# A value projection in products of 512 weight columns instead of 256, two units instead of four

## The chip, the cores and the metric

The kernel runs on one core of one Trainium2 chip. The metric is the device time of one execution in microseconds. The engines are TensorE (PE, with its weight loads PEld), VectorE (DVE), ScalarE (ACT), GpSimd (POOL, unused here but for start-up) and SyncE (SP), which issues the transfers of the weight stream. They run side by side and wait for one another by semaphores.

## The reference, cut to what matters

The reference is a stack of two transformer-like blocks on 256 tokens of width 1024, all in float32. The first block runs over a context and a latent sequence, two layers deep. Each of its mixers projects the normalised tokens `h`, among others into the keys, queries and values of a gated linear attention (`kg`, `qg`, `vg`), and it needs a running sum of log gates:

```python
GLA_HEADS = 4
GLA_DV = D_MODEL // GLA_HEADS           # 256, so vg has 1024 columns

def _mem_parts(pm, p):
    k, v, kg, vg, glr = _split(pm, MEM_SPLITS)
    ...
    gf, gb = _gla_log_gates(glr, p['gla_w_a2'], p['gla_b_a'])
    return k, v, _heads(kg, GLA_HEADS), _heads(vg, GLA_HEADS), gf, gb

def _gla_scan(q, k, v, logg, s0):
    ...
        b = jnp.cumsum(gc, axis=2)
        rel = jnp.where(lower, b[:, :, :, None, :] - b[:, :, None, :, :], -jnp.inf)
        a = jnp.einsum('bhid,bhjd,bhijd->bhij', qc, kc, jnp.exp(rel))
        o = jnp.einsum('bhid,bhde->bhie', qc * jnp.exp(b), s) + jnp.einsum('bhij,bhje->bhie', a, vc)
```

What the change touches is `vg = h @ w_vg`: 256 tokens by 1024 inputs by 1024 columns, done four times: layer 0 over the context, layer 0 over the latent sequence, layer 1 over the context (here only the memory is needed) and layer 1 over the latent sequence. These are called the first to fourth pass.

## The kernel before, in words

All dense weights come as one stream of *loads*. A load is 8 tiles of 128x128, 512 KB (`TILES = 8`). There are three slots for loads (`SLOTS = 3`). Each load goes through a relay:

- SP fetches load m into `w_raw` once the low part of load m-3 has been made (lines 442 to 447).
- ACT copies it in two halves, rounded, into `w_hi` (`split_to`, lines 1041 to 1053).
- DVE subtracts and gets `w_lo` (`lows`, lines 1619 to 1625).
- PE multiplies. Each product is done as three: high by high, high by low and low by high (L492 to L494 for most weights; L520, L522, L523 for the token-major ones). It waits for `lo_ready` at the first tile of each load.

The value products are *token-major*: the tokens are the stationary operand, the weights are moved through. One unit makes 256 of the 1024 columns, for two token tiles (tt = 0, 1), each in a PSUM bank of its own, over 8 steps k. A step takes 2 weight tiles and gives 6 products, so a load lasts 4 steps, and a unit takes 2 loads and 48 products. PE finishes the first bank three products ahead of the second. There are four banks `lin`.

ACT moves each finished bank into `VG` (line 1282). Its lead on the high parts hangs on this: `arrived(tiles)` (lines 1055 to 1063) adds the tiles of a result to its count, and makes high parts up to the load two beyond the one that holds the last tile counted, before it waits for the result. `moved` (lines 1065 to 1068), after the evacuation, goes on to the load two beyond the next tile. `w_used` guards the slots.

DVE has no part in the value products but the low parts. It accounts for units with `evac(k)`, which makes low parts up to the load that lies one beyond the unit's last one, and `scans` (line 1900) puts these calls between the eight running sums (L1910): after the sums h = 0 and h = 2 of each direction d. The first sum of a direction comes behind a product over four heads (L1905) and waits for ACT's logarithm. After the scans `gla` (line 1915) starts with the differences of the first level (L1933, L1934), ACT takes the exponential (L1335), DVE multiplies (L1948, L1949), PE multiplies (L735, L741). PE has units of other weights ("fill", the gates r and gg) in front of each such step. In the third pass the units run in `gla_memory`, and the scans are followed by the `hat` differences (L1888).

## Time and profile before

| | |
|---|---|
| timed runs | 3128.35, 3130.93, 3135.98 us, median 3130.93 |
| profiled execution | span 3131.0 us (the page gives no other time for it) |
| PE busy | 2893.9 us, 92% |
| PEld busy | 2742.6 us, 88% |
| DVE busy | 2204.3 us, 70% |
| ACT busy | 1515.2 us, 48% |
| mean granted PE clock | 0.952 of full speed |

Products overlap in their pipeline, so the duration of one (0.28 us) is longer than the distance at which the next one starts; the distance between start times is what counts. A row of a timeline gives start, duration, engine, line and operation; brackets at its end give the idle time in front of it and what ended this. "x2" means that several instructions are merged in a row, and the time is that from the first one's start to the last one's end.

### The profile page before, as it was taken

The numbers are of one execution on the slowest core, as the hardware profiler recorded it, in microseconds if no ns is written. First come the engines' busy times: TensorE is split into PE (matmuls) and PEld (weight loads), VectorE is DVE, ScalarE is ACT, GpSimd is POOL, SyncE is SP. The second block draws the span as 40 slices with busy tenths as digits, with TensorE's granted clock in tenths as the row PEclk, the third lists the DMA queues.
The fourth block names the chain that finished last, engine by engine and source line by source line (L and its number), as shares of the span: only waits on it lengthen the run. The fifth ranks groups of instructions, "written<-read, shape, count | busy, mean of one in ns | idle before, by whom it ended". The sixth has DMA issues, their size and how long they took to land.

```text
span 3131.0 us, 56569 instructions
## 1 busy us (share of the span) xinstructions
PE 2893.9 (92%) x21460; PEld 2742.6 (88%) x21460; DVE 2204.3 (70%) x3787; ACT 1515.2 (48%) x3106; POOL 0.2 (0%) x4
## 2 busy tenths in 40 slices
PE   8998989899899999989988899898999889998998
PEld 7998889799889878989978898788998779986998
DVE  6876677577789877866657898867666665565655
ACT  3544345444555434545555553454554455445554
POOL 0000000000000000000000000000000000000000
PEclk8999989899999989989989999898999899998999
DMA  7443434388543233435533423335453325541455
GB/s 258 145 151 98 132 124 153 120 278 266 190 145 118 95 107 125 150 111 178 182 99 117 145 88 102 108 122 186 150 180 115 108 81 183 169 141 35 162 182 167
DMA packets 123166, 451.11 MB, mean 144 GB/s; under 512 B 13728, under 2 KB 15776, under 8 KB 122192
## 3 DMA queue, kind: packets, MB, share of 16 engines
q1 hardware_dynamic: 108704, 393.35, 38.6%
q10 hardware_dynamic: 14256, 54.86, 5.1%
q8 instruction: 149, 2.44, 0.3%
q14 instruction: 57, 0.47, 0.1%
HBM read 447.10 MB, written 1.05 MB: 143 GB/s over the span
## 4 chain that ended last, share of the span: by engine, by line
PE 65%; DVE 23%; ACT 6%; DMA 3%; issue 3%; SPq 0%; ACTq 0%; DVEq 0%
PE lin L492 16%; PE lin L493 15%; PE lin L494 15%; DVE w_lo L1623 5%; DVE arena L1800 5%; PE lin L542 2%; PE aux L605 2%; ACT w_hi L1053 2%; DVE rstd L1648 2%; PE aux L741 1%; PE aux L670 1%; PE aux L596 1%; PE aux L649 1%; PE lin L505 1%; DMA w_raw<-in_stream 1%
## 5 line engine op out<-in xcount | busy, mean ns | idle before, releaser
L1623 DVE TENSOR_TENSOR w_lo<-w_raw,w_hi 128x1024 fp32r<-128x1024 f32 x720 | 875.9, 1223 | 380.1 <-ACT w_hi L1053 374.3
L492 PE MATMUL lin<-h_hi,w_hi 128*128 128x256 f32 x3584 | 1038.5, 290 | 36.5 <-DVE w_lo L1623 33.8
L493 PE MATMUL lin<-h_lo,w_hi 128*128 128x256 f32 x3584 | 1024.0, 286 | 0.0
L494 PE MATMUL lin<-h_hi,w_lo 128*128 128x256 f32 x3584 | 1023.3, 286 | 0.0
L1053 ACT ACTIVATE w_hi<-w_raw 128x512 fp32r<-128x512 f32 x1446 | 827.5, 623 | 148.3 <-PE lin L492 89.0
L492 PEld LDWEIGHTS lin<-h_hi,w_hi 128*128 128x128 f32 x3584 | 698.3, 195 | 48.1 <-issue 23.6
L493 PEld LDWEIGHTS lin<-h_lo,w_hi 128*128 128x128 f32 x3584 | 698.8, 195 | 0.4
L494 PEld LDWEIGHTS lin<-h_hi,w_lo 128*128 128x128 f32 x3584 | 697.8, 195 | 0.0
L492 PE MATMUL lin<-s_hi,w_hi 128*128 128x256 f32 x1392 | 407.0, 292 | 10.6 <-DVE w_lo L1623 7.2
L493 PE MATMUL lin<-s_lo,w_hi 128*128 128x256 f32 x1392 | 400.2, 287 | 0.0
L494 PE MATMUL lin<-s_hi,w_lo 128*128 128x256 f32 x1392 | 399.9, 287 | 0.0
L1800 DVE SCALAR_TENSOR_TENSOR arena<-arena,vec 128x256 f32<-128x256 f32 x720 | 291.0, 488 | 0.0
L492 PEld LDWEIGHTS lin<-s_hi,w_hi 128*128 128x128 f32 x1392 | 273.5, 196 | 18.3 <-issue 9.5
L493 PEld LDWEIGHTS lin<-s_lo,w_hi 128*128 128x128 f32 x1392 | 274.1, 197 | 0.8 <-issue 0.5
L494 PEld LDWEIGHTS lin<-s_hi,w_lo 128*128 128x128 f32 x1392 | 273.7, 197 | 0.0
L542 PEld LDWEIGHTS lin<-cvec,a_raw 128*128 128x128 f32 x928 | 119.1, 206 | 11.5 <-DMA a_raw<-in_ada 8.8
L1648 DVE RECIPROCAL rstd<-std 128x256 f32<-128x256 f32 (+1 forms) x34 | 59.4, 1748 | 96.4 <-ACT std L1082 96.4
L542 PE MATMUL lin<-cvec,a_raw 128*128 128x2 f32 x928 | 116.9, 257 | 7.2 <-DMA a_raw<-in_ada 7.2
L1201 ACT ACTIVATE gate_buf<-lin 128x256 f32<-128x256 f32 x110 | 42.2, 384 | 162.6 <-PE lin L494 136.3
L520 PE MATMUL lin<-w_hi,h_hi 128*128 128x256 f32 x320 | 94.6, 296 | 17.5 <-DVE w_lo L1623 17.3
L1203 ACT ACTIVATE y_buf<-lin 128x256 f32<-128x256 f32 x110 | 42.0, 382 | 132.4 <-PE lin L494 132.4
L505 PE MATMUL lin<-h_hi,w_hi 128*128 128x256 f32 x256 | 78.3, 306 | 22.5 <-DVE h_lo L1670 12.3
(270 smaller groups left out, 3965.9 us busy)
## 6 DMA issues: line engine op xcount, KB each, us to landing
w_raw<-in_stream SPq DMA_DIRECT2D x723, 512.0 KB, 3.4
a_raw<-in_ada ACTq DMA_DIRECT2D x58, 512.0 KB, 3.4
arena<-in_rows ACTq DMA_DIRECT2D x38, 512.0 KB, 5.5
arena<-in_first SPq DMA_DIRECT2D x2, 2048.0 KB, 19.4
X<-in_tokens SPq DMA_DIRECT2D x2, 1024.0 KB, 14.4
s_f<-in_ada SPq DMA_DIRECT2D x4, 512.0 KB, 10.6
arena<-in_ada SPq DMA_DIRECT2D x4, 512.0 KB, 17.4
arena<-in_const ACTq DMA_DIRECT2D x1, 1856.0 KB, 8.7
```

What stands on the lines that cost most here:

```text
L492: used(pe.matmul(o, whi, hi[:, k, :], start=k == 0, stop=False), first)
L493: pe.matmul(o, whi, lo[:, k, :], start=False, stop=False)
L494: mm = pe.matmul(o, wlo, hi[:, k, :], start=False, stop=k == kcs - 1)
L505: mm = pe.matmul(o[:, 0:S], whi, h_hi[:, k, :], start=k == 0, stop=False)
L520: mm = pe.matmul(o[:, 0:2 * P], xhi, whi, start=k == 0, stop=False)
L542: mm = pe.matmul(o[:, 0:2], w[:, k, :], cvec[:, k, :], start=k == 0, stop=k == KC - 1)
L605: mm = pe.matmul(aux[1][:, 0:S], c1("mean1024"), squares[:, k, :], start=k == 0, stop=k == KC - 1)
L1053: act.activation(w_hi[:, slot, part], w_raw[:, slot, part], ACT.Copy).then_inc(sems["hi_ready"], 1)
L1201: moved(act.activation(gate_buf[:, c % 2, :], o[:, 0:S], ACT.Silu))
L1623: dve.tensor_tensor(w_lo[:, m % SLOTS, :], w_raw[:, m % SLOTS, :], w_hi[:, m % SLOTS, :].bitcast(F32), ALU.subtract).then_inc(sems["lo_rea ...
L1648: step(dve.reciprocal(r, std[0:rows, slot, :]))
L1800: dve.scalar_tensor_tensor(CV[:, c, :], YP[:, c, tap:tap + S], v1(l, "conv_w", c * TAPS + tap), CV[:, c, :], ALU.mult, ALU.add).then_inc(s ...
```

## The change

The number of tiles of a step, so far fixed at 2, becomes a parameter, and the value projection of the linear attention takes 4 (the attention's own values keep 2). A unit then makes 512 columns and fills its two banks; there are two units in place of four, each with 4 loads and again 48 products. ACT counts 16 tiles for a bank instead of 8 and moves 128x512. DVE's calls between the scans go from four to two, after the first scan of each direction. The stream's order of tiles follows.

```diff
+VG_TILES = 4
+VG_UNITS = [("vg", c) for c in range(GH * GDV // (VG_TILES * P))]
+MEMORY_UNITS = [("kg", 2), ("kg", 3)] + VG_UNITS
...
-            def token_major():
-
-                banks = [bank(), bank()]
+            def token_major(tiles=2):
+
+                banks, cols = [bank(), bank()], tiles * P
                 for k in range(KC):
-                    whi, wlo, first = weight(2)
+                    whi, wlo, first = weight(tiles)
...
-                        mm = pe.matmul(o[:, 0:2 * P], xhi, whi, start=k == 0, stop=False)
+                        mm = pe.matmul(o[:, 0:cols], xhi, whi, start=k == 0, stop=False)
...
+                    cols = VG_TILES * P
                     for tt in range(QT):
-                        o = arrived()
-                        moved(act.activation(VG[:, tt, 2 * P * c:2 * P * (c + 1)], o[:, 0:2 * P], ACT.Copy))
+                        o = arrived(VG_TILES * KC // QT)
+                        moved(act.activation(VG[:, tt, cols * c:cols * (c + 1)], o[:, 0:cols], ACT.Copy))
...
-                        if beside and h % 2 == 0:
-                            beside(2 * d + h // 2)
+                        if beside and h == 0:
+                            beside(d)
...
-                    scans(lambda c: unit(l, ("vg", c)))
+                    scans(lambda c: unit(l, VG_UNITS[c]))
```

On ACT, in the first pass, from the first value unit on, this stands before (with what each waits for; L1282 evacuates a bank, two L1053 make the high part of a load):

```order
115 L1282 ACTIVATE arena<-lin3 128x256 [waits lin_done]
116 L1053 ACTIVATE w_hi<-w_raw 128x512 [waits landed0]
117 L1053 ACTIVATE w_hi<-w_raw 128x512
118 L1282 ACTIVATE arena<-lin0 128x256 [waits lin_done]
119 L1053 ACTIVATE w_hi<-w_raw 128x512 [waits landed1]
120 L1053 ACTIVATE w_hi<-w_raw 128x512
121 L1282 ACTIVATE arena<-lin1 128x256 [waits lin_done]
```

and this after it (the evacuation is now L1285, the high part L1055):

```order
115 L1055 ACTIVATE w_hi<-w_raw 128x512 [waits w_used,landed0]
116 L1055 ACTIVATE w_hi<-w_raw 128x512
117 L1285 ACTIVATE arena<-lin3 128x512 [waits lin_done]
118 L1055 ACTIVATE w_hi<-w_raw 128x512 [waits landed1]
119 L1055 ACTIVATE w_hi<-w_raw 128x512
120 L1055 ACTIVATE w_hi<-w_raw 128x512 [waits w_used,landed2]
121 L1055 ACTIVATE w_hi<-w_raw 128x512
122 L1285 ACTIVATE arena<-lin0 128x512 [waits lin_done]
```

The high part of the unit's fourth load moved ahead of the first evacuation, and two high parts now stand between the first and the second evacuation of a unit.

On DVE, at the same place, the product in front of the scans (L1905), the scans (L1910) and the low parts (L1623) are before:

```order
L1905 SCALAR_TENSOR_TENSOR arena<-arena 128x1024
L1910 SCALAR_TENSOR_TENSOR arena<-arena 128x256
L1623 TENSOR_TENSOR w_lo<-w_raw,w_hi 128x1024
L1910 SCALAR_TENSOR_TENSOR arena<-arena 128x256 x2
L1623 TENSOR_TENSOR w_lo<-w_raw,w_hi 128x1024 x2
L1910 SCALAR_TENSOR_TENSOR arena<-arena 128x256
L1905 SCALAR_TENSOR_TENSOR arena<-arena 128x1024
L1910 SCALAR_TENSOR_TENSOR arena<-arena 128x256
L1623 TENSOR_TENSOR w_lo<-w_raw,w_hi 128x1024 x2
L1910 SCALAR_TENSOR_TENSOR arena<-arena 128x256 x2
L1623 TENSOR_TENSOR w_lo<-w_raw,w_hi 128x1024 x2
L1910 SCALAR_TENSOR_TENSOR arena<-arena 128x256
```

and after (L1908, L1913 and L1626; L1936 is the first level difference):

```order
L1908 SCALAR_TENSOR_TENSOR arena<-arena 128x1024
L1913 SCALAR_TENSOR_TENSOR arena<-arena 128x256
L1626 TENSOR_TENSOR w_lo<-w_raw,w_hi 128x1024 x3
L1913 SCALAR_TENSOR_TENSOR arena<-arena 128x256 x3
L1908 SCALAR_TENSOR_TENSOR arena<-arena 128x1024
L1913 SCALAR_TENSOR_TENSOR arena<-arena 128x256
L1626 TENSOR_TENSOR w_lo<-w_raw,w_hi 128x1024 x4
L1913 SCALAR_TENSOR_TENSOR arena<-arena 128x256 x3
L1936 TENSOR_TENSOR arena<-arena 128x4x128
```

The low parts, seven as before, now stand in two runs of three and four, and three scans stand behind each run.

## Rows read from the trace of the kernel before

**Rows 1.** Page, head and busy time: us, share of the span, instructions.

```profile
span 3131.0 us, 56569 instructions
PE 2893.9 (92%) x21460; PEld 2742.6 (88%) x21460; DVE 2204.3 (70%) x3787; ACT 1515.2 (48%) x3106; POOL 0.2 (0%) x4
```

**Rows 2.** Page, the chain that ended last, by engine.

```profile
PE 65%; DVE 23%; ACT 6%; DMA 3%; issue 3%; SPq 0%; ACTq 0%; DVEq 0%
```

**Rows 3.** Groups by line and shape: busy us, mean ns | idle before, releaser.

```profile
L520 PE MATMUL lin<-w_hi,h_hi 128*128 128x256 f32 x320 | 94.6, 296 | 17.5 <-DVE w_lo L1623 17.3 <-ACT arena L1282 0.2
...
L1282 ACT ACTIVATE arena<-lin 128x256 f32<-128x256 f32 x32 | 12.1, 377 | 46.8 <-PE lin L523 46.8
...
L1298 ACT ACTIVATE arena<-lin 128x512 f32<-128x512 f32 x8 | 4.8, 597 | 14.9 <-PE lin L581 14.9
```

**Rows 4.** Timeline of PE, second pass: start us, duration us, instruction [idle before].

```profile
915.98 0.28 PE L520 MATMUL lin<-w_hi,h_hi 128*128 128x256 f32 x1
...
928.02 0.39 PE L520 MATMUL lin<-w_hi,h_hi 128*128 128x256 f32 x1 [3.24 <-DVE w_lo L1623]
928.24 0.28 PE L522 MATMUL lin<-w_lo,h_hi 128*128 128x256 f32 x1
928.36 0.28 PE L523 MATMUL lin<-w_hi,h_lo 128*128 128x256 f32 x1
```

**Rows 5.** Timeline of PE, third pass: plain float32 products of 256 columns.

```profile
1648.14 3.62 PE L596 MATMUL aux<-X,const 128*128 128x256 f32 x16
```

**Rows 6.** Timeline of ACT, second pass.

```profile
930.83 0.38 ACT L1282 ACTIVATE arena<-lin 128x256 f32<-128x256 f32 x1 [3.61 <-PE lin L523]
931.11 1.14 ACT L1053 ACTIVATE w_hi<-w_raw 128x512 fp32r<-128x512 f32 x2
...
942.88 0.38 ACT L1282 ACTIVATE arena<-lin 128x256 f32<-128x256 f32 x1 [3.55 <-PE lin L523]
```

**Rows 7.** Timeline of DVE, second pass.

```profile
926.77 1.20 DVE L1623 TENSOR_TENSOR w_lo<-w_raw,w_hi 128x1024 fp32r<-128x1024 f32 x1
...
932.29 1.22 DVE L1623 TENSOR_TENSOR w_lo<-w_raw,w_hi 128x1024 fp32r<-128x1024 f32 x1 [2.02 <-ACT w_hi L1053]
...
934.03 1.20 DVE L1905 SCALAR_TENSOR_TENSOR arena<-arena 128x1024 f32<-128x1024 f32 x1
...
939.19 1.26 DVE L1910 TENSOR_TENSOR_SCAN arena<-arena 128x256 f32<-128x256 f32 x2
...
944.33 1.23 DVE L1623 TENSOR_TENSOR w_lo<-w_raw,w_hi 128x1024 fp32r<-128x1024 f32 x1 [2.76 <-ACT w_hi L1053]
945.48 0.68 DVE L1910 TENSOR_TENSOR_SCAN arena<-arena 128x256 f32<-128x256 f32 x1
946.19 0.69 DVE L1933 TENSOR_TENSOR arena<-arena 128x512 f32<-128x512 f32 x1
```

**Rows 8.** Timeline of PE, second pass, behind the first gate unit.

```profile
949.96 1.29 PE L735 MATMUL aux<-arena 128*128 128x128 f32 x6 [3.88 <-DVE arena L1949]
```

**Rows 9.** First pass: timeline of PE and ACT, then the window from 144 to 148.

```profile
145.50 0.41 PE L522 MATMUL lin<-w_lo,h_hi 128*128 128x256 f32 x1
145.71 0.41 PE L523 MATMUL lin<-w_hi,h_lo 128*128 128x256 f32 x1
...
148.09 0.39 ACT L1282 ACTIVATE arena<-lin 128x256 f32<-128x256 f32 x1 [4.96 <-PE lin L523]
...
144.00:148.00 4.00, 4.00 (x22) 4.00 (x23) 2.17 (x3) 0.00 (x0) 0.00 (x0) 0.60 0.52 160
```

**Rows 10.** Timeline of DVE behind the scans, first, third and fourth pass.

```profile
163.45 0.69 DVE L1933 TENSOR_TENSOR arena<-arena 128x512 f32<-128x512 f32 x1
...
1651.29 2.36 DVE L1888 TENSOR_TENSOR s_f<-arena 128x1024 f32<-128x1024 f32 x2
...
1785.22 0.69 DVE L1933 TENSOR_TENSOR arena<-arena 128x512 f32<-128x512 f32 x1
```

**Rows 11.** Page, transfers: queue, count, KB each, median us from issue to landing.

```profile
w_raw<-in_stream SPq DMA_DIRECT2D x723, 512.0 KB, 3.4
```

More of the change, by code:

```diff
@@ L183 @@
 STATE_UNITS = [(kind, 2 * d + k) for d in range(2) for kind in ("kt", "st") for k in range(2)]
-MEMORY_UNITS = [("kg", 2), ("kg", 3)] + [("vg", c) for c in range(GH)]
+VG_TILES = 4
+VG_UNITS = [("vg", c) for c in range(GH * GDV // (VG_TILES * P))]
+MEMORY_UNITS = [("kg", 2), ("kg", 3)] + VG_UNITS
 def gla_steps(l, s):
@@ L511, in dense_together @@
                             done(mm)
-            def token_major():
-                banks = [bank(), bank()]
+            def token_major(tiles=2):
+                banks, cols = [bank(), bank()], tiles * P
                 for k in range(KC):
-                    whi, wlo, first = weight(2)
+                    whi, wlo, first = weight(tiles)
                     for tt, o in enumerate(banks):
                         xhi, xlo = h_hi[:, k, tt * P:(tt + 1) * P], h_lo[:, k, tt * P:(tt + 1) * P]
-                        mm = pe.matmul(o[:, 0:2 * P], xhi, whi, start=k == 0, stop=False)
+                        mm = pe.matmul(o[:, 0:cols], xhi, whi, start=k == 0, stop=False)
                         used(mm, first and tt == 0)
-                        pe.matmul(o[:, 0:2 * P], xhi, wlo, start=False, stop=False)
-                        mm = pe.matmul(o[:, 0:2 * P], xlo, whi, start=False, stop=k == KC - 1)
+                        pe.matmul(o[:, 0:cols], xhi, wlo, start=False, stop=False)
+                        mm = pe.matmul(o[:, 0:cols], xlo, whi, start=False, stop=k == KC - 1)
                         if k == KC - 1:
@@ L563, in unit @@
                 elif kind == "vg":
-                    token_major()
+                    token_major(VG_TILES)
                 elif kind == "kt":
@@ L859, in _ @@
                         dense(h_hi, h_lo)
-                    for c in range(GH):
-                        unit(l, s, ("vg", c))
+                    for u in VG_UNITS:
+                        unit(l, s, u)
                     gla(l, s)
@@ L1456, in _ @@
                     act.activation(small[:, 1, 14:15], c1("alpha")[:, 1:2], ACT.Exp)
-                    for c in range(GH):
-                        unit(l, ("vg", c))
+                    for u in VG_UNITS:
+                        unit(l, u)
                     gla(l, s)
@@ L1989, in gla_memory @@
                 evac(4 + len(MEMORY_UNITS[:2]))
-                scans(lambda c: unit(l, MEMORY_UNITS[2:][c]))
+                scans(lambda c: unit(l, VG_UNITS[c]))
                 dve.wait_ge(sems["x_ready"], n.at("x_ready"))
@@ L2124, in _ @@
                     convolve(l, next(pieces), y0)
-                    scans(lambda c: unit(l, ("vg", c)))
+                    scans(lambda c: unit(l, VG_UNITS[c]))
                     gla(l, s)
@@ L2363, in first_stack_tiles @@
         chunks = {"go": tiles(w["w_gla_o"]), "r": tiles(r), "gg": tiles(g_gla), "gc": tiles(g_conv), "kt": none, "st": none,
-                  "vg": [token_tiles(vg[:, j * 2 * P:(j + 1) * 2 * P]) for j in range(GH)]}
+                  "vg": [token_tiles(vg[:, j * VG_TILES * P:(j + 1) * VG_TILES * P]) for j in range(len(VG_UNITS))]}
         def unit(kind, c):
```

## The prediction

> **What bounds the kernel now.** I read the page first. The profiled execution spans 3131.0 us, against a median of 3130.93 us over the three timed runs, so the sum below is made against 3131.0 and moves over to the median unchanged. TensorE (PE) is busy 2893.9 us of it, 92% [rows 1], and the chain that ended last runs 65% over PE and 23% over VectorE (DVE) [rows 2]. From that alone a cheaper product would look like time saved. So I went next to the groups of instructions: the value products of this change (L520, with L522 and L523) come 320 times a line. 64 of each line belong to the attention's values, which keep two tiles; 256 of each, 768 in all, are changed. In front of L520 the engine sat idle for 17.5 us, nearly all of it for a low part w_lo from DVE [rows 3]. The third view is the timeline of each engine where the products run. The value products run four times, once in each of the four passes, and each time the same picture comes. I take the second pass, near 928 us, as the model.
>
> The reader is to see a relay in it. Each load holds 8 weight tiles. ScalarE (ACT) makes its high part in two pieces (L1053), DVE its low part (L1623), PE uses both. There are three slots. Call the loads of the value projection 1 to 8; load 9 is the next one, for the first gate unit. PE has used up 1 to 3 and stands idle 3.24 us until load 4 is ready at 928.02 [rows 4]; what it waits for is the low part that DVE starts at 926.77 [rows 7]. After that PE nearly never waits until 943. DVE mixes low parts with eight scans, and once these are done it starts the level differences (L1933) at 946.19 [rows 7]. PE's next non-fill work, L735 at 949.96, waits 3.88 us for DVE [rows 8]. So the end of this stretch is set by DVE, and its last low part (944.33) is set by ACT, whose evacuation at 942.88 waited for PE [rows 6, 7]. That is a loop through all three engines, and it is what the change alters.
>
> **The change part by part.**
>
> (a) *Products.* 768 products of 256 columns become 384 of 512, and 384 weight loads into the array go. Consecutive products of 256 columns start 0.12 us apart [rows 4]. No row shows 512 columns of this type. The bounds: twice the present distance, 0.24 us; and the bare columns, where 0.213 us is twice 256 columns at 2.4 GHz. The nearest row is the plain float32 product of 256 columns, which passes the columns twice: 16 take 3.62 us with the last one's 0.38, so (3.62 − 0.38)/15 = 0.216 us [rows 5]. I take 0.216. PE then issues 768 × 0.12 − 384 × 0.216 = 92.2 − 82.9 = 9.2 us less, 0 to 10.3 over the bounds. This is the whole possible gain, and it only counts where PE is what is waited for.
>
> (b) *Evacuations.* 32 of 256 columns at 377 ns become 16 of 512, for which the nearest row is the one for the state, 597 ns [rows 3]. The following instruction starts 0.28 us after a short one [rows 6]; I take 0.50 after a long one. ACT has idle time here, but one long evacuation stands directly in the loop above: +0.22 us each time.
>
> (c) *When the high parts are made.* This is the main term. ACT makes high parts only in step with evacuations: before waiting for a result it may go up to the load that is two beyond the last tile of that half unit, and further ones come after the evacuation. A unit used to hold two loads, so that when PE finished a unit, the first load of the next was already made. A unit now holds four loads and there are three slots. The order of ACT shows load 4 made ahead, then the first evacuation, and only then load 5. But the result arrives when PE has (nearly) finished load 4. PE has then nothing prepared: it must wait for evacuation, high part and low part, one after another. This comes twice a pass, before load 5 and before load 9.
>
> (d) *When the low parts are made.* DVE asks for low parts up to two loads past the unit it accounts for. Its first call (after the first scan) used to end with load 4; now it goes on to 5 and 6, and DVE sits there while three scans that were ready stand behind it. Its second call, after the scan number five, goes up to load 10 and leaves three scans behind load 10, where one stood before.
>
> *Working it out for the second pass.* Load 4 is ready at 928.02 as before, since DVE's own work sets that time. Before, the 21st product's result was picked up at 930.83 [rows 6]: 21 × 0.12 + 0.29. Now it is the 9th: 928.02 + 9 × 0.216 + 0.29 = 930.25, and PE has finished at 930.7. ACT starts the high part of load 5 at 930.75; a low part starts 1.18 us after that (931.11 to 932.29 [rows 6, 7]), at 931.93, and PE starts 1.25 us after the low part (926.77 to 928.02 [rows 4, 7]), at 933.18. PE idles 2.5 us where it did not before. DVE makes load 6 at 933.1 to 934.25, runs three scans at 0.60 (two take 1.26, one 0.68), then the 1.20 us product L1905 and one scan [rows 7], and reaches load 7 at 937.95, so PE has it at 939.2. PE needs 24 × 0.216 for loads 5 and 6 and is free at 938.36: 0.85 us idle. Loads 7 and 8: the result is picked up at 939.2 + 21 × 0.216 + 0.29 = 944.03 against 942.88 [rows 6]; the high part of load 9 starts at 944.53 and its low part at 945.71. Load 10's low part starts 1.14 later, 946.85; before, the differences began 1.86 us after such a start (944.33 to 946.19), and now two more scans lie between, so 946.85 + 1.86 + 1.20 = 949.91. Against 946.19 that is **3.7 us later**. PE has the fill product finished before and waits as before, so it is delayed by the same. The gain of PE is inside this number.
>
> The level steps behind it pass the work around PE, ACT and DVE, and all three have been moved together; I see no work there that could start without them, so I carry 3.7 through.
>
> *The other three passes.* In the first and the fourth pass PE ran partly at the lower clock level after its 3.2 us of idle: products there start 0.21 apart, the granted clock of that stretch is 0.60 [rows 9]. There the long product takes 0.427 and gains nothing by its width, but the result wanted is still nine long products instead of 21 short ones: picked up about 147.3 instead of 148.09 [rows 9], so 0.2 better than in the second pass, +3.5 us each (differences now at 163.45 and 1785.22 [rows 10]). The third pass (the memory pass) has hat differences (L1888, at 1651.29 [rows 10]) in place of level differences behind the scans; the same working gives +3.5. Sum: 3.7 + 3 × 3.5 = 14.2 us.
>
> At 0.24 us a product each pass adds 9 × 0.024 + 21 × 0.024 = 0.7 us, 2.9 in all. The transfer of a load takes 3.4 us from issue to landing [rows 11]; load 8 can be fetched when load 5's low part is made, 933.2, and is there at 936.6, before DVE reaches it at 939.1; so no transfer is on the path.
>
> (e) *Clock.* Two more idle stretches a pass (2.5 us each) and one of 0.85. Before, idles of 3.2 us left PE at the lower level for about 3.3 us in the first pass and not at all in the second [rows 4, 9]. Such a stretch costs 1.3 to 1.7 us of products, where PE is on the path. Bounds: nothing, and one for each of the eight new stalls, 8 × 1.65 = 13 us. I take 1.5 us. Forecast: 3131.0 + 14.2 + 1.5 = 3146.7, say **3147 us**, slower by 0.5%.
>
> The Trainium skill, page "TensorE: Matmul & The Clock Gate", section "A second HAM failure mode: psum-queue depth-cycling", tells of a kernel with products of 512 columns that goes round its PSUM banks, pauses shortly between groups and swings between the clock levels. That is this change's new pattern; rows of before show the swing after idles of 3.2 us only. By the page the clock term would lie near its upper bound; by the rows it is small.
>
> **The rivals.**
>
> *Product width wins* (faster). If ACT had a high part ready when a unit ends, the two new stalls would not exist, the scans would not be late, and (a) would count where PE is bound: at most 9.2 us, giving 3122. It needs the three slots to hold four loads' worth of lead. Against it stands the order, which has the high parts of loads 5 and 6 behind the evacuation. For it only the 92% of PE. It decides from the point at which load 5 is ready within 2.3 us less than worked out, about as PE finishes load 4.
>
> *The delay is made up later* (no change). DVE starts the levels 3.7 us late, but if the level steps of a pass are bound by PE's fill, and not by DVE, some fill could be done in the wait. Then only PE's own loss counts: two stalls of 2.5 and one of 0.85 less 2.3 saved are 3.5 us, and a waiting PE (3.88 us, [rows 8]) could swallow half of it: 4 × 1.7 = 7, giving 3138. Against it: the fill is placed by step, in front of the wait.
>
> *The clock* (slower still). Each new stall brings a stretch at the lower level, near the bound of (e): 3131 + 14 + 12 = 3157. For it: long idles in front of two of the three other places did so. Against it: the new ones are shorter.
>
> *The change doesn't do what it says.* The order shows 512 columns in L520 to L523's successors, one product per half unit and k; this is excluded.
>
> **How the numbers follow.** Main case, 3141 to 3153 by itself (pitch, small clock costs, half a microsecond a pass in my hand-offs): 0.72. Made up later, 3135 to 3140: 0.11. Clock, over 3153: 0.12. Width wins: 0.05. The range takes in most of the two neighbours: 3137 to 3157. 0.3% is 9.4 us, about what a measurement of this kernel can tell from none. Slower by over 0.3% (above 3140.3): 0.72 + 0.12, and a little of the second case, 0.85. Faster: the better half of the width case, 0.03. Same: 0.12.
>
> **What would show it.** Products of 512 columns 0.216 us apart, 0.24 if the width gains nothing. ACT idle before the first evacuation of each unit, and the high parts of two loads behind it in one run. PE idle about 2.5 us for w_lo twice a pass and under 1 us once; the idle before the value products grows from 17.5 us to about 17.5 + 4 × 3.4 = 31 less those that count at the gate unit behind. The first level differences of passes one, two and four start 3.5 to 3.7 us later after the first value product than now (30.2 us after it in the second pass: 915.98 to 946.19 [rows 4, 7]). The forecast is wrong if PE passes from load 4 to 5 without waiting, or if the differences are late but the end of the level steps is not.

## The result, and the profile after

The changed kernel took 3156.1 us (median of 4 runs, 3145.13 to 3165.68) against 3130.31 us for the kernel before in the same comparison: ratio 1.0074, 95% interval 1.0048 to 1.01. In a second comparison it took 3155.81 against 3130.84, ratio 1.0083 (1.0069 to 1.0097). It is slower by 25 to 26 us where 16 were forecast; the time lies inside the range, just under its upper end.

The page of the changed kernel, head, busy time and the first line of the chain, which answer to [rows 1, 2]:

```profile
span 3163.9 us, 55793 instructions
...
PE 2909.3 (92%) x21076; PEld 2734.5 (86%) x21076; DVE 2204.4 (70%) x3787; ACT 1515.0 (48%) x3090; POOL 0.2 (0%) x4
...
PE 66%; DVE 22%; ACT 6%; issue 3%; DMA 3%; ACTq 0%; DVEq 0%; SPq 0%
```

The view of the cores (span, mean granted clock):

```profile
core 0: 3163.9 us, clock 0.947
```

PE has 384 products fewer, as (a) said, and is nevertheless busy 15.4 us longer: the clock fell from 0.952 to 0.947 of full speed. DVE and ACT are busy as long as before. The profiled execution is 33 us longer than the one before, more than the 26 of the medians, since it is the longest of the four runs.

The groups (columns as in [rows 3]):

```profile
L522 PE MATMUL lin<-w_hi,h_hi 128*128 128x512 f32 (+1 forms) x192 | 74.2, 386 | 25.5 <-DVE w_lo L1626 25.4
...
L1285 ACT ACTIVATE arena<-lin 128x512 f32<-128x512 f32 x16 | 9.4, 590 | 49.5 <-PE lin L525 49.5
...
L494 PE MATMUL lin<-h_hi,w_hi 128*128 128x256 f32 x3584 | 1039.0, 290 | 44.9 <-DVE w_lo L1626 42.2
```

The line of the group L494 in the kernel before, for comparison:

```profile
L492 PE MATMUL lin<-h_hi,w_hi 128*128 128x256 f32 x3584 | 1038.5, 290 | 36.5 <-DVE w_lo L1623 33.8
```

The idle time in front of the value products grew from 17.5 to 25.5 us, that in front of the dense products, to which the gate unit behind them belongs, from 36.5 to 44.9: together 16.4 us more idle time, nearly all of it for w_lo.

The two waits that are new lie one in each group. The timeline of PE in the second pass, which answers to [rows 4]:

```profile
929.56 0.40 PE L522 MATMUL lin<-w_hi,h_hi 128*128 128x512 f32 x1
...
941.30 0.50 PE L522 MATMUL lin<-w_hi,h_hi 128*128 128x512 f32 x1 [3.39 <-DVE w_lo L1626]
...
943.14 0.63 PE L522 MATMUL lin<-w_hi,h_hi 128*128 128x512 f32 x1
943.57 0.63 PE L524 MATMUL lin<-w_lo,h_hi 128*128 128x512 f32 x1
944.00 0.63 PE L525 MATMUL lin<-w_hi,h_lo 128*128 128x512 f32 x1
...
947.70 0.48 PE L522 MATMUL lin<-w_hi,h_hi 128*128 128x512 f32 x1 [1.79 <-DVE w_lo L1626]
...
949.57 0.63 PE L524 MATMUL lin<-w_lo,h_hi 128*128 128x512 f32 x1
...
957.81 0.39 PE L524 MATMUL lin<-w_lo,h_hi 128*128 128x512 f32 x1
...
960.08 0.39 PE L525 MATMUL lin<-w_hi,h_lo 128*128 128x512 f32 x1
...
962.86 0.55 PE L494 MATMUL lin<-h_hi,w_hi 128*128 128x256 f32 x1 [2.40 <-DVE w_lo L1626]
...
969.42 1.87 PE L737 MATMUL aux<-arena 128*128 128x128 f32 x8 [1.96 <-DVE arena L1952]
```

Ahead of 941.30 is the old wait for load 4. The waits of 1.79 and 2.40 us are new: before load 5 and before load 9, the two places named. What the forecast did not have are the products between and behind them, which start 0.43 us apart: PE is at the lower of its two clock levels for 8 products from 942.34 to 945.90, for 8 more from 949.18 to 952.75, and for 15 of 256 columns from 962.86. At the full level ten steps from 957.81 to 960.08 are 0.227 us each. The windows over this stretch, of after and then of the same stretch of before (columns: stretch, its length, busy time and count of PE, PEld, DVE, ACT, POOL, granted clock, DMA share, GB/s):

```profile
928.00:967.00 39.00, 31.42 (x133) 25.56 (x132) 23.11 (x32) 20.37 (x32) 0.00 (x0) 0.87 0.38 124
```

```profile
915.00:950.00 35.00, 27.57 (x227) 26.99 (x225) 25.57 (x35) 22.68 (x39) 0.00 (x0) 1.00 0.45 152
```

The relay itself, first the timeline of ACT and then of DVE, after, second pass (to be held against [rows 6, 7]):

```profile
944.66 0.60 ACT L1285 ACTIVATE arena<-lin 128x512 f32<-128x512 f32 x1 [5.74 <-PE lin L525]
945.16 2.17 ACT L1055 ACTIVATE w_hi<-w_raw 128x512 fp32r<-128x512 f32 x4
...
959.83 0.60 ACT L1285 ACTIVATE arena<-lin 128x512 f32<-128x512 f32 x1 [6.24 <-PE lin L525]
```

```profile
946.33 2.36 DVE L1626 TENSOR_TENSOR w_lo<-w_raw,w_hi 128x1024 fp32r<-128x1024 f32 x2 [5.08 <-ACT w_hi L1055]
948.61 1.85 DVE L1913 TENSOR_TENSOR_SCAN arena<-arena 128x256 f32<-128x256 f32 x3
...
952.22 1.20 DVE L1626 TENSOR_TENSOR w_lo<-w_raw,w_hi 128x1024 fp32r<-128x1024 f32 x1
...
961.49 2.36 DVE L1626 TENSOR_TENSOR w_lo<-w_raw,w_hi 128x1024 fp32r<-128x1024 f32 x2 [6.65 <-ACT w_hi L1055]
963.77 1.85 DVE L1913 TENSOR_TENSOR_SCAN arena<-arena 128x256 f32<-128x256 f32 x3
965.65 0.69 DVE L1936 TENSOR_TENSOR arena<-arena 128x512 f32<-128x512 f32 x1
```

ACT stands 5.74 us before the evacuation with slots whose high part it could make, and afterwards makes two loads' high parts in one go; DVE waits 5.08 us for them while three scans are behind it in its queue. All this is the picture of steps (c) and (d). From the first value product (929.56) to the first differences (965.65) it is 36.1 us, against 30.2 before.

### The profile page after: what moved, and what is told of

It reads as the page before. It is cut to its first block, busy times and chain, and to the rows that moved or that the text cites. A ratio compares the mean times of both kernels' runs of the same rounds, so it can differ in the third digit from the quotient of the medians.

```text
span 3163.9 us, 55793 instructions
## 1 busy us (share of the span) xinstructions
PE 2909.3 (92%) x21076; PEld 2734.5 (86%) x21076; DVE 2204.4 (70%) x3787; ACT 1515.0 (48%) x3090; POOL 0.2 (0%) x4
## 4 chain that ended last, share of the span: by engine, by line
PE 66%; DVE 22%; ACT 6%; issue 3%; DMA 3%; ACTq 0%; DVEq 0%; SPq 0%
PE lin L494 15%; PE lin L495 15%; PE lin L496 15%; DVE w_lo L1626 5%; DVE arena L1803 5%; PE lin L544 3%; PE aux L607 2%; ACT w_hi L1055 2%; DVE rstd L1651 2%; PE aux L743 1%; DMA w_raw<-in_stream 1%; PE aux L598 1%; PE aux L672 1%; PE aux L651 1%; PE lin L507 1%
## 5 line engine op out<-in xcount | busy, mean ns | idle before, releaser
L1626 DVE TENSOR_TENSOR w_lo<-w_raw,w_hi 128x1024 fp32r<-128x1024 f32 x720 | 874.4, 1222 | 403.2 <-ACT w_hi L1055 397.7
L494 PE MATMUL lin<-h_hi,w_hi 128*128 128x256 f32 x3584 | 1039.0, 290 | 44.9 <-DVE w_lo L1626 42.2
L1055 ACT ACTIVATE w_hi<-w_raw 128x512 fp32r<-128x512 f32 x1446 | 826.5, 623 | 163.7 <-PE lin L494 89.2
L494 PEld LDWEIGHTS lin<-h_hi,w_hi 128*128 128x128 f32 x3584 | 698.6, 195 | 58.3 <-issue 31.6
L494 PE MATMUL lin<-s_hi,w_hi 128*128 128x256 f32 x1392 | 408.2, 293 | 11.9 <-DVE w_lo L1626 8.4
L494 PEld LDWEIGHTS lin<-s_hi,w_hi 128*128 128x128 f32 x1392 | 274.5, 197 | 20.3 <-issue 9.8
L544 PEld LDWEIGHTS lin<-cvec,a_raw 128*128 128x128 f32 x928 | 119.6, 207 | 13.6 <-DMA a_raw<-in_ada 10.9
L522 PE MATMUL lin<-w_hi,h_hi 128*128 128x512 f32 (+1 forms) x192 | 74.2, 386 | 25.5 <-DVE w_lo L1626 25.4
## 6 DMA issues: line engine op xcount, KB each, us to landing
arena<-in_ada SPq DMA_DIRECT2D x4, 512.0 KB, 17.3
```

The lines of the kernel that those rows point to most:

```text
L494: used(pe.matmul(o, whi, hi[:, k, :], start=k == 0, stop=False), first)
L522: mm = pe.matmul(o[:, 0:cols], xhi, whi, start=k == 0, stop=False)
L544: mm = pe.matmul(o[:, 0:2], w[:, k, :], cvec[:, k, :], start=k == 0, stop=k == KC - 1)
L1055: act.activation(w_hi[:, slot, part], w_raw[:, slot, part], ACT.Copy).then_inc(sems["hi_ready"], 1)
L1626: dve.tensor_tensor(w_lo[:, m % SLOTS, :], w_raw[:, m % SLOTS, :], w_hi[:, m % SLOTS, :].bitcast(F32), ALU.subtract).then_inc(sems["lo_rea ...
```

## The experiments

To place a gain or a loss I measured in each trace the same four stretches, from the first value product of a pass to the first differences behind its scans (in before 131.90 to 163.45, 915.98 to 946.19, 1619.68 to 1651.29, 1753.52 to 1785.22). "Inside" is their sum, and "outside" the rest of the span, whose instructions are the same in all kernels but the one with fills at the levels. "Slow" counts, over the whole trace, the stretches of over 1 us in which products start 0.21 us (256 columns) or 0.43 us (512) apart. "Time" is the median of the timed runs less that of the kernel before in the same comparison.

| kernel | time | ratio (95%) | the four stretches | inside | outside | slow |
|---|---|---|---|---|---|---|
| before | 0 | | 31.5, 30.2, 31.6, 31.7 | 125.1 | 3005.9 | 33 |
| changed | +25.8 | 1.0074 (1.0048 to 1.0100) | 34.7, 36.1, 36.7, 36.4 | 143.9 | 3020.0 | 42 |
| `again`: the same | +25.0 | 1.0083 (1.0069 to 1.0097) | 37.1, 36.1, 36.8, 35.0 | 144.9 | 3010.8 | 38 |
| `lead` | +17.3 | 1.0054 (1.0039 to 1.0069) | 32.8, 31.9, 33.2, 32.6 | 130.5 | 3015.4 | 37 |
| `dve` | +19.9 | 1.0061 (1.0047 to 1.0075) | 35.3, 35.3, 34.0, 33.5 | 138.1 | 3014.0 | 37 |
| `both` | +2.1 | 1.0012 (1.0001 to 1.0023) | 29.6, 30.8, 30.8, 30.6 | 121.8 | 3007.9 | 32 |
| `warm` | +18.0 | 1.0056 (1.0043 to 1.0069) | 37.1, 37.1, 36.7, 37.1 | 147.9 | 2999.0 | 33 |
| `warm5` | +20.6 | 1.0073 (1.0054 to 1.0091) | 35.9, 35.5, 36.7, 34.9 | 143.1 | 3003.3 | 38 |
| `narrow` | +28.9 | 1.0087 (1.0074 to 1.0100) | 35.4, 37.0, 37.2, 36.8 | 146.5 | 3021.2 | 43 |
| `bothnarrow` | +6.6 | 1.0021 (1.0012 to 1.0029) | 31.8, 31.9, 31.2, 31.1 | 125.9 | 3006.3 | 35 |
| `bothwarm` | +13.7 | 1.0036 (1.0023 to 1.0049) | 30.9, 30.8, 30.8, 30.8 | 123.2 | 3020.6 | 35 |
| `bothwarm6` | -6.4 | 0.9978 (0.9962 to 0.9993) | 29.5, 29.6, 29.2, 29.6 | 117.9 | 3007.2 | 32 |
| `bothwarm6g` | +0.8 | 1.0005 (0.9993 to 1.0016) | 30.1, 29.6, 29.2, 29.3 | 118.1 | 3022.4 | 30 |
| `beforewarm6` | -2.5 | 0.9989 (0.9978 to 1.0001) | 30.2, 30.2, 30.1, 30.2 | 120.7 | 3008.4 | 29 |

Inside repeats well (143.9 and 144.9 for the same kernel), outside does not (3020.0 and 3010.8). So for inside one trace tells something, and for outside only the medians do. Part of outside is plainly chance: up to the first value product nothing is changed, and yet this first stretch takes 131.9 us in the trace of before, the shortest of all, and 131.9 to 136.1 over the fourteen traces.

The timed runs say something of the clock too, since each has its own span and mean granted clock. At the lower level PE has half its clock, so span × (1 − clock) is what a run has lost against one wholly at the full level; it is at most that, as the lower level costs nothing while PE is idle. The rest, span × clock, holds the relay, the products and the fills. This is an estimate. The means, less those of the kernel before in the same comparison (17, 16 or 29 runs), in us, with standard errors:

| kernel | runs | span × clock | span × (1 − clock) |
|---|---|---|---|
| `again` | 5 | +13.2 ± 1.5 | +12.2 ± 2.1 |
| `lead` | 6 | +5.4 ± 1.8 | +10.8 ± 3.4 |
| `dve` | 5 | +5.6 ± 1.5 | +13.8 ± 3.0 |
| `both` | 12 | -3.9 ± 1.4 | +7.3 ± 2.3 |
| `warm` | 5 | +17.0 ± 1.6 | 0.0 ± 2.1 |
| `warm5` | 6 | +13.3 ± 1.5 | +9.2 ± 3.0 |
| `narrow` | 5 | +12.5 ± 2.2 | +16.3 ± 3.2 |
| `bothnarrow` | 11 | +1.1 ± 1.2 | +4.6 ± 1.5 |
| `bothwarm` | 5 | +3.5 ± 2.7 | +7.9 ± 3.1 |
| `bothwarm6` | 12 | +1.3 ± 1.3 | -7.8 ± 2.1 |
| `bothwarm6g` | 12 | +6.8 ± 1.2 | -4.8 ± 1.4 |
| `beforewarm6` | 12 | -0.3 ± 1.0 | -1.6 ± 1.5 |

The 13.2 of `again` stands beside a forecast of 14.2 for the relay, and the 12.2 beside one of 1.5 for the clock.

### The relay: ACT's lead and DVE's order

My theory was that the loss comes from the two orders, (c) and (d); the rivals were the clock and the long product itself. First the changed kernel once more, for its spread.

> The changed kernel once more, unaltered, so that more of its runs and a second trace stand beside runs of the kernel before on one chip. The relay theory (ACT's high parts and DVE's scans are late behind each value unit) says 3 to 4 us a pass at the value products, some 14 us in all, and the first trace shows about that there; its span is 33 us longer than before, so some 18 us came in elsewhere. Theory A, chance in the clock: the second trace has the same 3 to 4 us at the value products and a different amount elsewhere, and the runs spread over 15 us or more. Theory B, a fixed cost elsewhere: the second trace shows the same extra stretches at the same places (most of all between 700 and 900 us and between 1700 and 1950 us), and the median stays at +22 to +26 us.

It repeated, 3155.81 us (3149.44 to 3160.89).

`lead` gives ACT back the high part of the next load before it waits for a result:

```diff
-                        o = arrived(VG_TILES * KC // QT)
+                        o = arrived((3 * TILES, TILES)[tt])
```

> Only ACT's count is changed: it books 24 tiles for the first bank of a value unit and 8 for the second, in place of 16 and 16, and so makes the high part of load 5 (and 9) before it waits for the first bank. DVE's order stays as in the changed kernel. Relay theory: PE passes from load 4 to 5 without its stall of 2.5 us; DVE's three scans behind load 6 stay late, so PE waits about 1.9 us for load 7; the first level differences come about 1.6 us a pass later than in the kernel before instead of 3.7: about 8 us faster than the changed kernel. Rival, width: products of 512 columns themselves cost the time, by the clock or by another way: then it stays within 2 us of the changed kernel.

3148.16 us: 7.7 us less than `again` in time, and 14.4 less inside (144.9 to 130.5). The PE timeline of `lead` in the second pass, every wait in front of a load from 4 to 9:

```profile
935.90 0.50 PE L522 MATMUL lin<-w_hi,h_hi 128*128 128x512 f32 x1 [3.69 <-DVE w_lo L1626]
...
945.95 0.50 PE L522 MATMUL lin<-w_hi,h_hi 128*128 128x512 f32 x1 [1.59 <-DVE w_lo L1626]
```

The first is the old wait before load 4. The waits before load 5 and load 9 are gone; what remains is (d), the low part of load 7 that stands behind three scans, which makes 1.59 us of idle where the changed kernel's slow products hid it. No product of this pass is slow. The time followed only by half; outside this trace shows 4.6 more than `again`. By the split of the timed runs 5.4 us are left of the relay's 13.2, where the expectation had 1.6 a pass, and nearly all of the clock's share stays (10.8 against 12.2).

`dve` gives DVE its finer mixture of scans and low parts back:

```diff
+            def value_lows(l, c):
+                if c % 2 == 0:
+                    lows(tile_at[n.at("lin_evac") + 2] // TILES + SLOTS - 3)
+                else:
+                    unit(l, VG_UNITS[c // 2])
...
-                        if beside and h == 0:
-                            beside(d)
+                        if beside and h % 2 == 0:
+                            beside(2 * d + h // 2)
...
-                scans(lambda c: unit(l, VG_UNITS[c]))
+                scans(lambda c: value_lows(l, c))
```

> Only DVE's order is changed: the low parts stand between the eight scans as in the kernel before (1, 2, 2, 2 behind the sums h = 0 and 2 of each direction) in place of 3 and 4. ACT stays as in the changed kernel. Relay theory: the stall of PE before loads 5 and 9 stays at about 2.5 us, the one of 0.85 before load 7 goes, and two scans less stand behind load 10: the differences come about 2.2 us a pass later than before instead of 3.7, some 5 to 6 us faster than the changed kernel. Rival, width: within 2 us of it.

3150.76 us, 5.1 less than `again`, and 6.8 less inside. In the second pass PE keeps both new waits, with slow products around them; what is saved are the scans behind the last low part. The timeline of PE:

```profile
942.42 0.47 PE L522 MATMUL lin<-w_hi,h_hi 128*128 128x512 f32 x1 [1.80 <-DVE w_lo L1626]
...
957.61 0.55 PE L494 MATMUL lin<-h_hi,w_hi 128*128 128x256 f32 x1 [2.40 <-DVE w_lo L1626]
```

`both` has the two edits together, and still the long products and long evacuations.

> Both edits together, with products of 512 columns kept. Relay theory: no stall before loads 5 and 9, 0.7 us before load 7, and the first differences 0.7 us a pass earlier than in the kernel before: 3 us faster than the kernel before (3126 to 3130), about 25 us faster than the changed kernel if everything it lost hangs on the relay, about 17 us if the part elsewhere stays. Rival, width: slower than the kernel before by 10 us or more.

3132.89 us over 12 runs: the loss is gone but for 2 us, and inside is 3.3 us better than before. The timelines of `both` in its second pass, PE, ACT and DVE:

```profile
924.51 0.50 PE L522 MATMUL lin<-w_hi,h_hi 128*128 128x512 f32 x1 [3.69 <-DVE w_lo L1626]
```

```profile
928.10 0.60 ACT L1285 ACTIVATE arena<-lin 128x512 f32<-128x512 f32 x1 [4.91 <-PE lin L525]
```

```profile
930.91 0.69 DVE L1920 TENSOR_TENSOR_SCAN arena<-arena 128x256 f32<-128x256 f32 x1
...
933.35 2.33 DVE L1626 TENSOR_TENSOR w_lo<-w_raw,w_hi 128x1024 fp32r<-128x1024 f32 x2
935.60 1.27 DVE L1920 TENSOR_TENSOR_SCAN arena<-arena 128x256 f32<-128x256 f32 x2
...
943.23 0.69 DVE L1943 TENSOR_TENSOR arena<-arena 128x512 f32<-128x512 f32 x1
```

After the old wait for load 4 (924.51) PE waits for no other load until the first level product, and one or two scans stand between low parts, not three. The evacuation still starts 3.59 us behind load 4, but nothing waits for it now. So the two orders together account for 23 of the 25 us of time and for all of the loss inside. Alone they give 14.4 and 6.8 inside, together 23.1; in time they give 7.7 and 5.1 alone and 22.9 together. The time is thus not the sum of the parts: while one of the causes stands, the other's repair is only half worth its size. By the split the rest goes with the clock: span × clock falls by 7.8, 7.6 and 17.1 us (`lead`, `dve`, `both` against `again`), and span × (1 − clock) hardly falls in the first two. Why it stays up there is open, and even `both` has 7.3 of it more than the kernel before.

### The width

`narrow` is the changed kernel, with two products of 256 columns for each of 512 in the steps k = 1 to 7; `bothnarrow` does the same to `both`. Only the form of the products differs.

```diff
-                        mm = pe.matmul(o[:, 0:cols], xhi, whi, start=k == 0, stop=False)
+                        for a in range(0, cols, 2 * P if k else cols):
+                            c = slice(a, a + 2 * P if k else cols)
+                            mm = pe.matmul(o[:, c], xhi, whi[:, c], start=k == 0, stop=False)
```

> The changed kernel with its units, evacuations and orders, but in steps k = 1 to 7 each product of 512 columns is two of 256 again (step 0 stays wide, so that the bank is opened once). Relay theory: all the loss stays, and 0.24 - 0.227 = 0.013 us for each of 84 products a pass comes on top where PE is waited for, at most 1.1 us a pass: 0 to 4 us slower than the changed kernel. Width theory (the long products themselves cost the time): it comes back to the kernel before, 20 us or more faster than the changed kernel.

> The kernel with both orders mended (ACT's lead and DVE's low parts), and in steps 1 to 7 products of 256 columns in place of 512. What this adds to the mended kernel is what the width is worth with the relay in order: by the row distances 1.1 us a pass at most, so 0 to 4 us slower than it. If the width did harm by itself, it would be faster than it.

`narrow` took 3160.34 us, 4.5 more than `again`, and `bothnarrow` 3138.08, 5.2 more than `both`. These are runs of two comparisons; each against its own kernel before, it is 3.9 and 4.6. By the measured distances the split should cost 7/8 × 384 × (2 × 0.12 − 0.227) = 4.4 us. The intervals of each pair overlap, so the times alone don't show it. With the relay in order, inside (125.9 against 121.8) and the split (+1.1 against -3.9) agree with it; with the late relay inside grows by 1.6 to 2.6 and span × clock not at all, so there it isn't shown. What is excluded is the rival, that the long products cost the time: `narrow` would then have come back by 20 us or more. It also shows whether the long product makes the slow stretches. Its PE timeline, second pass:

```profile
936.97 0.39 PE L524 MATMUL lin<-w_hi,h_hi 128*128 128x256 f32 x1 [3.28 <-DVE w_lo L1628]
...
938.00 0.42 PE L526 MATMUL lin<-w_lo,h_hi 128*128 128x256 f32 x1
938.22 0.42 PE L527 MATMUL lin<-w_hi,h_lo 128*128 128x256 f32 x1
...
943.63 0.47 PE L524 MATMUL lin<-w_hi,h_hi 128*128 128x512 f32 x1 [2.03 <-DVE w_lo L1628]
...
945.09 0.63 PE L527 MATMUL lin<-w_hi,h_lo 128*128 128x512 f32 x1
```

Behind both waits the products of 256 columns, too, fall to a distance of 0.21 us, and the count of slow stretches is 43 against 42. The slow stretches go with the waits, not with the width.

### The clock: fills in the waits

`warm` puts 10 products that nobody reads behind each value unit of the changed kernel, three of whose four passes run this code (`warm5` puts 5 there).

```diff
                     for u in VG_UNITS:
                         unit(l, s, u)
+                        keep_clock(10)
```

> The changed kernel with ten plain float32 products of 256 columns (0.216 us each, into a bank that nobody reads) put on PE behind each value unit, where it stands idle 2.4 us in the changed kernel. Clock theory (in both traces of the changed kernel the products behind the second stall run 7 or 8 long at the lower level, 0.43 in place of 0.23 us, which the prediction had not put in): the stall of 2.4 us is filled, that slow stretch goes, and 1.6 us a pass come back, with the seven or so that came in elsewhere unchanged: 5 to 7 us faster than the changed kernel. Relay alone: the fill hides in the stall and changes nothing, within 2 us of the changed kernel; where the fill itself runs at the lower level it takes 4.3 us and makes it up to 2 us a unit slower.

> The changed kernel with five plain float32 products behind each value unit in place of ten. In the traces with ten and twelve, such a product takes two records of 0.216 us, so 0.43 us, and ten took 4.5 us in a stall of 2.4: the next load began 1.7 us late, and the slow stretch was gone all the same. Clock theory: five take 2.2 us, fit the stall, and if they keep the level up the 1.7 us come back too: 4 to 12 us faster than with ten (3138 to 3146). If five are too few to hold the level, it is the changed kernel's time again within 4 us.

`warm`: 3149.42 us, 6.4 less than `again` (7.0 where each is taken against its own kernel before), as much as expected. But the reason was only half right. Inside it lost 3.0 us, since ten fills outlast the wait they stand in (in the second pass from 936.91 to 941.41, 4.5 us, where PE of the changed kernel waited 1.79), while outside its trace is the shortest of all. `warm5` had to be better yet if that were the story; it was not: 3153.68 us, 4.3 more than `warm` (2.6 against the kernels before, and the intervals overlap), inside 143.1. So the 6.4 us of `warm` are not what the clock in the new waits gave back. By the split they are the clock all the same: `warm` has no more of span × (1 − clock) than the kernel before, where `again` has 12.2, and pays 3.8 for its fills; `warm5` keeps 9.2. Its trace places most of that outside the passes, and why it comes there stays open.

`bothwarm` is `both` with 12 fills in the old wait, in front of load 4 (in the third pass load 3, where that wait stands), in the kernel without new waits.

```diff
-            def token_major(tiles=2):
+            def token_major(tiles=2, warm_at=None):
...
                 for k in range(KC):
+                    if k == warm_at:
+                        keep_clock(12)
...
-                    token_major(VG_TILES)
+                    token_major(VG_TILES, None if c else 4 if (l, s) == (1, CTX) else 6)
```

> The kernel with both orders mended, and twelve plain float32 products (2.6 us) put on PE in the first value unit of each pass, just ahead of the load for which it stands idle 3.2 to 3.7 us. Clock theory: the slow stretch of 3.3 us behind this stall goes, 1.5 us a pass where PE is waited for: 3 to 6 us faster than the mended kernel, so 3125 to 3130, at or below the kernel before. Rival: that stretch is covered by DVE's scans anyway, and nothing changes.

It fell: 3145.11 us, 12 more than `both`. The PE timeline shows one part of why:

```profile
930.77 5.34 PE L616 MATMUL aux<-const 128*128 128x256 f32 x24
935.76 0.58 PE L524 MATMUL lin<-w_hi,h_hi 128*128 128x512 f32 x1
```

Twelve fills are 24 records of 0.21 us and hold PE for 5.0 us, in a wait of 3.69; without them load 4 would have started near 930.55 + 0.39 + 3.69 = 934.6, so it is some 1.1 us late. That is no loss of 12, though: inside `bothwarm` is 1.4 over `both`, outside 12.7 in the one trace of each.

`bothwarm6` has 6 fills in the same place, `beforewarm6` the same 6 in the kernel before, and `bothwarm6g` 6 more in front of the first level product of a pass (`if j == 0: keep_clock(6)` in `gla`).

> The mended kernel with six such products ahead of load 4 in place of twelve, which took 5.0 us in a stall of 3.7 and came out 12 us slower than the mended kernel. Six take 2.6 us and fit. Clock theory: the slow stretch behind the stall goes without a delay, 1 to 1.5 us a pass: 3126 to 3131, equal to or below the kernel before. If filling this stall only moves the slow stretches to other places of the program, it stays at 3140 to 3146.

> The kernel before with the six products in its own stall of 3.2 us (first, second and fourth pass: ahead of load 4; third pass: ahead of load 3). Clock theory: the slow stretch behind it (three of four passes, 1.3 to 1.7 us each) goes: 2 to 5 us faster than the kernel before. If stretches move: within 3 us of it, or slower, as with the twelve.

> The same with six more ahead of the first level product of each full pass, where PE waits 3.8 us for DVE and a slow stretch of 3.5 us follows in all traces. Clock theory: another 1.5 us in each of three passes, 3 to 5 us faster than with six alone. If stretches only move: no gain.

`bothwarm6` took 3126.72 us over 12 runs, ratio 0.9978 (0.9962 to 0.9993): the one version that beats both kernels, by 0.2%. Its PE timeline, second pass:

```profile
922.63 2.75 PE L616 MATMUL aux<-const 128*128 128x256 f32 x12
926.48 0.50 PE L524 MATMUL lin<-w_hi,h_hi 128*128 128x512 f32 x1 [1.10 <-DVE w_lo L1628]
```

The fills end before the load is there, PE still waits 1.10 us for it and starts just when it did in `both` (3.69 us behind the end of the product before, 922.40 + 0.39), and the products behind it come at the full level. All four passes shrink to 29.2 to 29.6 us. The kernel before gains in the same way in three of its passes (31.5 to 31.7 became 30.1 to 30.2), 2.5 us in time, with an interval that just includes no change. `bothwarm6` is 3.9 us ahead of `beforewarm6` in the same comparison. `bothwarm6g` was a miss: 3133.94, 7.2 more than `bothwarm6`, with the same inside and 15.2 us more outside. In its second pass the fills do what they were put there for: the products behind the first level product start at the full distance, 0.12 us. And the granted clock of its trace is no lower (0.954 in both), so the 15.2 us can't be put down to more time at the lower level; outside PE is busy 5.8 us longer, less than the 7.8 of the new fills (3 × 2.6), and idle 9.6 us longer. What causes the idle time is open.

### What varies outside

The stretch from the differences of the first pass to the first value product of the second holds the same instructions in these kernels. Windows over it, of before, of the changed kernel and of `bothnarrow`:

```profile
163.45:915.98 752.53, 695.88 (x5208) 668.55 (x5207) 562.39 (x988) 347.26 (x711) 0.00 (x0) 0.94 0.50 166
```

```profile
168.25:929.56 761.31, 700.12 (x5212) 672.42 (x5210) 562.79 (x988) 347.56 (x711) 0.00 (x0) 0.94 0.50 165
```

```profile
164.94:908.23 743.29, 688.71 (x5209) 662.51 (x5208) 562.90 (x988) 347.39 (x711) 0.00 (x0) 0.96 0.51 168
```

It takes 743.3 to 761.3 us over the fourteen traces (one of them, `bothwarm6g`, has its fills in it), and 761.3 and 750.1 in the two of the changed kernel. DVE and ACT are busy equally long in all of them; PE's busy time and clock differ. The three shortest (743.3, 746.7 and 748.8) have a granted clock of 0.95 to 0.96, the two longest (756.1 and 761.3) one of 0.94. But the clock isn't all: before and the changed kernel both have 0.94 here and are 8.8 us apart, 4.2 of them PE's busy time and 4.6 its idle time. So this stretch changes from one execution to the next, in part with the time that PE stands at the lower level. The medians of `bothwarm` and `bothwarm6g` say that the whole program's time also depends on where fills stand, by 7 to 12 us. I know of no rule for it from these runs.

What is outside must thus not be booked to the change from one trace: of the 4.9 us that `again` has there over before, 4.1 lie ahead of the first value product (136.0 against 131.9), where nothing is changed.

## Why the prediction was right, and where it was not

**Direction and mechanism** were right. PE passes into load 5 and load 9 only after evacuation, high part and low part; undoing the two orders takes the loss away, 3155.8 to 3132.9 us.

**(a) Products.** 0.227 us, inside the bounds 0.213 to 0.24, and 5% over the 0.216 taken. The row for it was misread: a plain float32 product of 256 columns leaves two records, as the 12 fills with their 24 records show, so the row of 16 [rows 5] was of 8 products 0.43 us apart. A record's 0.216 was near the truth by accident of its size. The saving in issue is 92.2 − 384 × 0.227 = 5.0 us instead of 9.2; `bothnarrow` agrees with it, `narrow` neither shows nor excludes it.

**(b) Evacuations.** 590 ns forecast as 597; high part 0.50 us after its start (944.66 to 945.16), as taken.

**(c), (d) The orders.** The steps from load 4 on, against the forecast for the second pass, counted from the start of load 4: load 5 on PE 6.40 us (5.16 forecast), load 7's low part 10.92 (9.93), result of the second unit picked up 18.53 (16.01), differences 24.35 (21.89, and 18.17 before). The 1.24 of the first and the 1.28 that come until the pick-up are not mistakes in the relay: they are 5 of the first 9 products at the lower level (5 × 0.2 = 1.0) with 9 × 0.011 for the pitch, and then 8 slow ones in load 5 (1.6) with 45 × 0.011 = 0.5, less the idle of 0.85 that they swallow. The hand-offs themselves, low part to PE 1.37 (1.25 taken), high to low part 1.17 (1.18), held.

**The waits.** Of the 2.5 forecast before load 5 the row shows 1.79, since PE ends load 4 1.9 us late, by the slow products in front (945.90 is 4.6 behind 941.30, against 2.7 forecast), and load 5 starts only 1.2 late. The 0.85 before load 7 vanished behind slow products, and showed itself as 1.59 in `lead`, which has none there. Before the gate unit stand 2.40. Over the kernel 16.4 us more idle, nearly all for w_lo, where about 13.6 were said (4 × 3.4).

**The carry through all passes** was right. Inside, the four passes lost 3.2, 5.9, 5.1 and 4.7 us (`again`: 5.6, 5.9, 5.1 and 3.3), where the sum had 3.5, 3.7, 3.5 and 3.5. "The delay is made up later" fell: nothing behind the scans gave time back. Part of the 3.88 us wait of [rows 8] was used up (1.96 are left), for the most part by the 15 slow products of the gate unit (15 × 0.09 = 1.4).

**(e) Clock: the step that failed.** It was given 1.5 us of 3131, out of bounds 0 to 13. Inside, 18.8 and 19.9 us less the 14.2 of the relay leave 4.6 and 5.7. Of that the pitch can have 4 × 0.6 = 2.4 at most; the slow products have the rest, and more where they swallow idle time. Outside, the medians have another 25.8 − 18.8 = 7.0 and 25.0 − 19.9 = 5.1 us, where the forecast had none. Together that is 8 to 12 us beside a relay of about 14, and the split of the timed runs gives much the same (at most 12.2 ± 2.1 beside 13.2 ± 1.5). Inside it is shown to be the lower level of PE, row by row; outside the split says that it is mostly the clock, but no experiment isolates it, and a part of it can be chance. So the time came out inside the range, near its upper end, though the clock term was missed by about 10 us; the width of the range, which took in the clock as a rival, is what covered that. The mistake of reasoning was to go from idles of 3.2 us, which left PE at the lower level in some passes and not in others, to nearly no cost for shorter ones: a wait of 1.8 us, close behind one of 3.4 to 3.7, was followed by 8 slow products, in the second pass and again in the fourth. In `lead` a wait of 1.59 us, 10 us behind the old one, was followed by none. "The clock" as a rival (3157) got the time nearly right and had a slow stretch for each new wait; there were 9 more in one trace and 5 more in the other, for 8 new waits (6 of the 9, and all of the 5, inside the four passes).

The Trainium skill, page "TensorE: Matmul & The Clock Gate", section "A second HAM failure mode: psum-queue depth-cycling", speaks of such pauses between groups of products and a clock that swings. Here the trace agrees with it as to the swings (granted clock 0.87 against 1.00 in the windows above), and the run `narrow` adds that 512 columns are not needed for it.

**Width wins** fell as a forecast for this change, and came true for another: with ACT's lead and DVE's order restored, the long products are worth about 5 us against short ones (`both` against `bothnarrow`), and with the wait filled the kernel passes the one before, by 0.2%. **Doesn't do what it says** was excluded rightly.

## What to carry to other kernels

When a unit of work is made twice as large, look at everything that counts in units: here a lookahead of ACT and the calls of DVE between its scans were tied to the unit's end, and they lost 23 us where the wider product gave 5. Count a new wait of TensorE with the products behind it, which may run at half speed, above all when another wait lies just ahead; take that from both sides in the range, and not near nothing. Fill a wait, if at all, by less than it lasts (6 fills in a wait of 3.7 us helped, 12 cost 12 us), and time it: `warm`, whose fills outlast their wait, gained 6 us, and `bothwarm6g`, whose fills fit, lost 7.

## What the runs showed of the hardware

- A product of 512 columns of this type follows the last after 0.227 us, two of 256 after 0.24: the gain by width is 5% at the full clock level, and nothing at the lower one (0.427 against 2 × 0.213).
- A plain float32 product of 256 columns is two records of 0.21 us each.
- The time of a stretch of 5,200 unchanged products is not a constant: 743 to 761 us over fourteen executions, with a granted clock of 0.94 to 0.96 (one of the fourteen has 12 records of fills in it). Against that a single pair of traces can't show a gain of 5 us; stretches of 30 us around the change, four per execution, could (143.9 and 144.9 for one kernel in sum).
- What stays open: why fills at one place change the rest of the program (`warm` outside the shortest and with the highest clock, 0.955; `bothwarm` 13 us longer outside than its partner, with 0.949 against 0.951; `bothwarm6g` 15 us longer at an equal clock), and so also which part of the change's 5 to 7 us outside belongs to it by a mechanism that could be foreseen.
